# The low parts of fifteen 512-column value tiles move from VectorE to GpSimd in an 8-core transformer layer

**Trace summary.** How to read it: one execution, slowest core, us unless ns; L and a number is a source line. 1 busy time by engine, 2 the same in 40 slices (tenths; PEclk the granted TensorE clock), 3 DMA queues, 4 the chain that set the end, 5 groups by cost and what they waited for, 6 DMA issues and landing times.

```text
span 468.3 us, 6243 instructions; the slowest of 8 cores (460.5 to 468.3 us)
## 1 busy us (share of the span) xinstructions
PE 447.4 (96%) x2218; PEld 374.4 (80%) x2218; DVE 336.1 (72%) x640; ACT 270.4 (58%) x405; POOL 87.5 (19%) x44
## 2 busy tenths in 40 slices
PE   6999999999999999999999979999998998999993
PEld 6888888898877878888888867887888987888872
DVE  3597746172269899999999975357965574588894
ACT  4657745162257456666676556557754444487872
POOL 0000000007104556566555620000000000000000
PEclk9999999999999999999999997999999999999998
DMA  6668951532155899989789789954149537789922
GB/s 203 172 195 249 269 174 49 180 109 94 46 180 163 308 291 318 330 261 318 251 292 291 226 209 216 253 198 166 45 129 271 150 105 223 254 268 314 339 84 92
DMA packets 36476, 96.98 MB, mean 207 GB/s; under 512 B 4636, under 2 KB 6940, under 8 KB 36444
## 3 DMA queue, kind: packets, MB, share of 16 engines
q1 hardware_dynamic: 35580, 94.19, 64.6%
q10 hardware_dynamic: 864, 2.38, 1.9%
HBM read 94.97 MB, written 1.58 MB: 206 GB/s over the span
## 4 chain that ended last, share of the span: by engine, by line
PE 71%; DVE 13%; DMA 6%; issue 5%; ACT 4%; POOL 1%; POOLq 0%; SPq 0%; DVEq 0%; ACTq 0%
PE bank L1243 19%; PE bank L1247 19%; PE bank L1245 19%; DVE w_lo L918 6%; DMA w_raw<-w_stream 6%; PE bank L1276 3%; DVE W L1017 2%; PE bank L1355 2%; ACT w_hi L637 2%; PE bank L1403 2%; PE bank L1322 1%; PE bank L1324 1%; PE bank L1323 1%; PE bank L1391 1%; DVE TB L1088 1%
## 5 line engine op out<-in xcount | busy, mean ns | idle before, releaser
L637 ACT ACTIVATE w_hi<-w_raw 128x512 fp32r<-128x512 f32 (+2 forms) x141 | 111.9, 798 | 93.0 <-PE bank L1247 45.7
L918 DVE TENSOR_TENSOR w_lo<-w_raw,w_hi 128x512 fp32r<-128x512 f32 (+2 forms) x119 | 101.9, 867 | 65.2 <-ACT w_hi L637 64.8
L1243 PE MATMUL bank<-w_hi,hn_hi 128*128 128x512 f32 (+2 forms) x304 | 106.7, 385 | 1.7 <-DVE w_lo L918 1.1
L1245 PE MATMUL bank<-w_lo,hn_hi 128*128 128x512 f32 (+2 forms) x304 | 103.7, 375 | 0.0
L1247 PE MATMUL bank<-w_hi,hn_lo 128*128 128x512 f32 (+2 forms) x304 | 103.7, 375 | 0.0
L1243 PEld LDWEIGHTS bank<-w_hi,hn_hi 128*128 128x128 f32 x304 | 57.5, 190 | 13.4 <-DVE w_lo L918 1.7
L1245 PEld LDWEIGHTS bank<-w_lo,hn_hi 128*128 128x128 f32 x304 | 57.8, 190 | 11.0 <-issue 1.0
L1247 PEld LDWEIGHTS bank<-w_hi,hn_lo 128*128 128x128 f32 x304 | 57.7, 190 | 10.4
L598 POOL TENSOR_TENSOR w_lo<-w_raw,w_hi 128x1024 fp32r<-128x1024 f32 (+1 forms) x22 | 52.2, 2374 | 59.1 <-ACT w_hi L637 39.2
L1243 PE MATMUL bank<-hn_hi,w_hi 128*128 128x512 f32 x128 | 41.4, 400 | 2.2 <-DVE w_lo L918 2.2
L1245 PE MATMUL bank<-hn_lo,w_hi 128*128 128x512 f32 x128 | 41.1, 397 | 0.0
(11 more groups left out here) (196 smaller groups left out, 706.8 us busy)
## 6 DMA issues: line engine op xcount, KB each, us to landing
w_raw<-w_stream SPq DMA_DIRECT2D x57, 512.0 KB, 5.5
w_raw<-w_stream SPq DMA_DIRECT2D x81, 256.0 KB, 4.9
x_raw<-x_turned SPq DMA_DIRECT2D x15, 512.0 KB, 6.7
w_raw_own<-w_stream SPq DMA_DIRECT2D x14, 512.0 KB, 5.2
w_raw_out<-w_stream SPq DMA_DIRECT2D x12, 512.0 KB, 6.0
w_raw_early<-w_stream SPq DMA_DIRECT2D x9, 512.0 KB, 6.1
w_raw_idx<-w_stream SPq DMA_DIRECT2D x5, 512.0 KB, 6.6
xn_raw<-mem_rows ACTq DMA_DIRECT2D x4, 512.0 KB, 5.5
```

The source lines that it names most:

```text
L637: act.activation(w_hi[:, n % NW, 0:w], raw, ACT.Copy).then_inc(s.w_high, 1)
L918: dve.tensor_tensor(dst, raw, hi.bitcast(F32), ALU.subtract).then_inc(s.w_low_dve, 1)
L1243: pe.matmul(d, hi, r, start=start, stop=False)
L1245: pe.matmul(d, hi, r, start=False, stop=False)
```

**Timings so far.**

| | us |
|---|---|
| time, median of 3 runs | 475.56 (471.58 to 487.37) |
| the profiled execution's own time | 470.1 |
| span of its slowest core (3) | 468.3 |
| spans of the 8 cores | 460.5 to 468.3 |
| PE busy | 447.4 (96%) |
| DVE busy | 336.1 (72%) |
| ACT busy | 270.4 (58%) |
| POOL busy | 87.5 (19%) |

**Reference program.**

```python
hn = rms_norm(h, g_norm[layer])
proj = hn @ w_in[layer]
(aq, ak, av, bq, bk, bv, iq, ik, iw, cq, gate) = jnp.split(proj, split_points, axis=-1)
oa = sliding_window_sink_attention(...)      # 16 heads, window of whole chunks
ob = indexed_sparse_attention(...)           # an indexer picks the top 256 keys of each query
oc = memory_cross_attention(...)             # 256 memory tokens
y = jnp.concatenate([oa, ob, oc], axis=-1) * jax.nn.silu(gate)
h = h + y @ w_out[layer]
return rms_norm(h, g_final)
```

**Modification.** The rule that gives a tile's low part to POOL now also takes the value tiles of the own-tile stage (position 0 of a step), but for the first one. POOL_LOWS and DVE_LOWS, which all waits on low parts use, follow from the rule. Each step then has three POOL tiles (512, 1024 and 1024 columns) and two DVE tiles of 1024 columns.

```diff
 def by_pool(n):
 
-    return n - NW + 1 in CHOOSE_AT
+    return n - NW + 1 in CHOOSE_AT or T_3A + STEP <= n < T_3B and light(n) is None
```

**Outcome.** The kernel now needs 1.1% more time.

The kernel with the change takes 1.0106 times the time of the kernel before (95% interval 1.0080 to 1.0132), about 5 us more on some 470. The ratios here leave out the runs in which a die ran at a lower granted clock, and so the plain median after, 491.5 us of 21 runs, is not used.

What follows compares the result with a forecast made beforehand. TensorE was taken to bound the stage, DVE second. 0 in the steady steps, -0.6 us at the edge and perhaps +0.3 early gave about -0.4 us: predicted 474.5 us, range 469.5 to 480.

Steps and rivals of the forecast that it cites:

- TensorE sets the pace of the stage: Own and value tiles' stage: TensorE, busy all the time from 187 to 257 us, gains nothing in steps of 8.16 us.
- DVE is the second bound: Steady step: choosing and subtractions fill 8.0 us of DVE; the change takes off 0.68 us in fifteen steps, 10 us in all.
- GpSimd works 6.1 us in a step of 8.16: Steady step: GpSimd gets about 1.28 us more, 2.41 + 2.41 + 1.28 = 6.1 us, and no wait arises.
- The next GpSimd tile moves by only 0.26 us: Steady step: that tile starts at 208.0 instead of 207.74 and ends near 210.4, before TensorE's 212.
- its last wide subtraction comes 0.6 us sooner at the end of the stage: Stage's end: DVE reaches this subtraction some 0.6 us sooner, freeing a buffer for reload; the edge gains about 0.6 us.
- The way to the other side: Early steps: value buffers free 0.7 us later, TensorE waits 4 to 10 us in all: 484 us; over 2% slower 0.06.

**Why the prediction was wrong.**

The main cause of the slowdown: the low parts of a step are made in a loop that passes from DVE to GpSimd and back, since a GpSimd subtraction holds back a DVE subtraction that reads two SBUF tiles, and since GpSimd also waits until DVE has made all its low parts before that tile. Before the change the loop took 7.88 us and hid behind TensorE's 8.16 us. The change took some 0.6 us of DVE out of it and put 1.25 us of GpSimd in: 7.88 - 0.6 + 1.25 = 8.53, and the trace after shows 8.53. (A step has one value tile and four own tiles; GpSimd makes the low parts of the first and third own tile, DVE those of the second and fourth.) Fifteen steps at 0.37 us give 5.6 us; the stage grew by 5.75 us, and the whole kernel by 1.06%, about 5 us.

Point by point:

- **TensorE sets the pace of the stage.** Right for before: it was busy 23.00 of 23 and 24.00 of 24 us. The 0.68 us saved on DVE could win nothing there, as was said.
- **DVE is the second bound, with 8.0 us of work in a step.** The durations named for it (two rounds of choosing of 2.4 us, subtractions of 1.25, 1.53 and 0.68 us) add up to 8.26, since printed durations overlap a little. From one round of choosing to the same round of the next step (207.25 to 215.41) they fill the whole 8.16 us, and 0.28 of it (1.53 less 1.25) is time in which DVE was held. Read so, the 0.28 us is the room of the loop.
- **GpSimd works 6.1 us in a step of 8.16 and therefore has room.** The sum was right, the conclusion was the step that failed. Its idle time was taken as room, though GpSimd can start only behind DVE, and DVE only behind GpSimd. With 1.38 us of further GpSimd work in the kernel before, DVE's work unchanged, the step went from 8.16 to 9.24 us and the kernel to 1.029 times its time. GpSimd's idle time lay in waits inside the loop, so of over 3 us only 0.28 was slack.
- **The next GpSimd tile moves by only 0.26 us, to an end near 210.4, before TensorE needs it.** That was followed for one tile, and not on to the tiles behind. GpSimd's end at 210.4 holds DVE's subtraction (end near 211.5), that holds GpSimd's next tile, that the next of DVE, and so the shift comes back in the next step, larger each time (8.53 - 8.16 = 0.37 us), until TensorE waits 0.5 us once in each step (14 waits, 7.1 us, from 150 to 270 us). The sign stood in the rows before: one 1024-column subtraction of DVE in each step took 1.53 us, while the other, which met only the last 0.17 us of GpSimd's, took 1.25, and each ended 1.07 to 1.08 us behind a GpSimd subtraction. The prediction counted both durations as work.
- **DVE becomes free, and its last wide subtraction comes 0.6 us sooner at the end of the stage.** It did not become free: its subtraction of the second own tile went from 1.53 to 2.50 us and its busy share stayed. With the choosing in the kernel after cut to half its columns, over 2 us of DVE's work less in a step, the step stayed at 8.52 us. The idle time of TensorE at the end of the stage grew by 0.65 us (3.25 to 3.90) instead of shrinking by 0.6. It was 4.27 us also when the loop was short again (fills for the tile behind the value tile), so the longer steps do not explain it.
- **The way to the other side: value tiles' raw buffers come free late, and TensorE waits for loads in the early steps.** Not what happened. ScalarE's waits for loads did grow, from 10.2 to 13.5 us between 150 and 270 us, but TensorE waited there for GpSimd's low parts alone and never for a high part. With the value tiles still on GpSimd and the tile behind them filled, the step was 8.16 us. With GpSimd's wait on DVE before the value tiles taken away, their low parts ended 2.60 us behind their high parts against 1.45 before, and the kernel was at 1.002 times before.

What shows the exclusion and not mere lateness: when GpSimd filled the low part of the tile behind the value tile with zeros instead of subtracting, for a longer time (2.74 against 2.41 us) and with all waits in place, DVE's subtraction took 1.22 us in place of 2.50 and the step returned to 8.16. The Trainium skill states this in "SBUF — State Buffer", section "Who interferes with whom": a DVE instruction with two SBUF inputs contends with a GpSimd instruction that reads SBUF, not with one that only writes. Both halves agree with this case: 2.50 us beside a subtraction, 1.22 us beside fills. The two instructions of a round of choosing, with one large input each, kept 1.22 and 1.21 us beside GpSimd's subtractions.

What the exclusion alone does not explain: when the moved subtraction was itself replaced by fills that read nothing, the kernel became slower still (1.027, step 9.07), in step with the fills' longer time. For that instruction only its length in the loop counts. The hand-off by semaphore has a share too: without the wait before the value tiles the step was 8.25 us, 0.28 less. So the 0.37 us of a step vanish when either the exclusion at the wide tile goes, or nearly when that one hand-off goes; both are parts of the one loop that passed TensorE's step by 0.37 us. Left open: why the slowest core's span grew less in the profiled execution (3.7 us) than the median of the cores (6.2 us), and what makes the 0.65 us at the end of the stage.

**What to carry to other kernels.**

Before work is moved to an engine that looks 60% busy, follow the chain of hand-offs once around: DVE to GpSimd and back to the same point. Its length, here 7.88 us, stands against the pace of the bounding engine, here 8.16, and the difference, 0.28 us, is all the room there was, whatever the idle share said. Where the two engines share work on SBUF tiles, a duration that varies (1.25, 1.53, 2.50 us for one shape) and that always ends a fixed time behind the other engine's instruction (here 1.07 to 1.08 us) holds waiting, recorded as busy time.

**What was new about the hardware.**

- DVE's recorded busy time includes the time in which GpSimd holds it: a 128x1024 subtraction was recorded with 1.22 us beside fills, 2.50 beside a subtraction of GpSimd and, with half the choosing on DVE, 3.06 us; the long ones ended 1.07 us behind GpSimd's. The other way round GpSimd's 512-column subtraction was recorded with 2.28 us in place of 1.29.
- An instruction that was already held went on sooner than one that waited for a semaphore: GpSimd started 0.15 us behind DVE's recorded end with the wait in order, and without it, by the estimate 216.77 - 1.29 = 215.48 against 215.62, about 0.14 us ahead of it. The step was 0.28 us shorter. Spans on GpSimd are rough; the 0.28 us is a difference of distances between starts.
- A fill of 512 columns on GpSimd took 0.56 us (three in 1.69), and a DVE subtraction ran through beside fills in 1.22 us; moving 512 columns of a subtraction cost 1.25 us on GpSimd for 0.6 on DVE.
